# A streaming encoder layer on one core: output and down projections as products of fp16 pairs, scaled by whole-tensor powers of two

### Which function is being tuned?

```python
D_MODEL, W_A, W_B, D_FF = 1024, 512, 512, 2816

def branch_merge(x, oa, ob, gate_a, gate_b, subln_b, w_oa, w_ob, w_out):
    ...
    ya = oa.reshape(B, T, W_A) @ w_oa
    yb = ob.reshape(B, T, W_B) @ w_ob
    m = jax.nn.sigmoid(gate_a) * ya + jax.nn.sigmoid(gate_b) * yb
    return x + m @ w_out

def conv_ffn(x, prev_u, g_ffn, w_up, conv_w, conv_b, w_down):
    T = x.shape[1]
    u = rms_norm(x, g_ffn) @ w_up
    up = jnp.concatenate([prev_u, u], axis=1)
    c = conv_w[0] * up[:, :T] + conv_w[1] * up[:, 1:T + 1] + conv_w[2] * up[:, 2:T + 2] + conv_b
    a, b = jnp.split(c, 2, axis=-1)
    out = (jax.nn.silu(a) * b) @ w_down
    return x + out, up[:, -(CONV_W - 1):]
```

### What was edited?

The merged activations m, w_out, the gated products g and w_down become fp16 pairs under one power of two for each whole tensor. For w_out and w_down it comes from the maximum of the tensor; for m and g from bounds computed from maxima of their factors. All of w_oa, w_ob, w_out, w_up and w_down is therefore read once more before use, in pieces of 128 by 1024: 30 pieces by VectorE and 8 by ScalarE during three B units, 8 by VectorE in the merge, 14 by VectorE and 22 by ScalarE in the output projection. The maximum of each up-projection tile just before its split is gone. w_out is split during the merge and stays resident. The merge has two pairs of gate buffers. Some semaphores are shared (left out below).

```diff
+PEAKS_D = [(0, 0), (0, 1), (1, 0), (1, 1), (2, 0), (2, 1), (3, 1), (4, 1), (6, 0), (7, 0)]
+PEAKS_A = [(1, 0), (4, 1), (7, 1)]
+BRANCH_PIECES, OUT_PIECES, UP_PIECES, DOWN_PIECES = 8, 8, 44, 22
+UP_IN_MERGE = [1] * 8
+UP_IN_OUT = [3, 3, 3, 3, 2, 0, 0, 0]
+PEAK_UNITS = (4, 5, 6)
+UP_IN_UNITS = UP_PIECES - sum(UP_IN_MERGE) - sum(UP_IN_OUT)
+DOWN_IN_OUT = [3, 3, 3, 3, 3, 3, 2, 2]
...
+        if kind == "B":
+            for n, slot in enumerate(PEAKS_D):
+                slots.setdefault(slot, []).append(("PD", n))
+            for n, slot in enumerate(PEAKS_A):
+                slots.setdefault(slot, []).append(("PA", n))
...
-    w_f = [[sb3(f"wf_{'hl'[h]}{s}", [P, KB, P], F16)[:] for h in range(2)] for s in range(2)]
     s3m = ExitStack()
     sb3m, _ = alloc(s3m)
-    ms = [sb3m(f"m_{'hl'[h]}", [P, KB, T], F32R) for h in range(2)]
+    ms = [sb3m(f"m_{'hl'[h]}", [P, KB, T], F16) for h in range(2)]
+    wo_raw = [sb3m(f"wo_raw{i}", [P, D]) for i in range(2)]
+    wo_hl = [sb3m(f"wo_{'hl'[h]}", [P, KB, D], F16) for h in range(2)]
+    sb3m("o_pad", [P, 122144 - 120096 >> 2])
     s3o = ExitStack()
     sb3o, _ = alloc(s3o)
     os_ = [sb3o(f"o_{'hl'[h]}", [P, KB, T], F32R) for h in range(2)]
-    gates = [sb3o(f"gate{i}", [P, T]) for i in range(2)]
+    gates = [[sb3o(f"gate{x}{g}", [P, T]) for g in range(2)] for x in range(2)]
     mt = [[sb3o(f"m_{'ab'[g]}{x}", [P, 364]) for g in range(2)] for x in range(2)]
+    up_st = [sb3o(f"up_st{i}", [P, D]) for i in range(3)]
...
-    gsp = [sb5(f"g_{'hl'[h]}", [P, max(GROUPS), T], F32R) for h in range(2)]
+    sb5("ones_stay", [P, 2 * P])
+    gsp = [sb5(f"g_{'hl'[h]}", [P, max(GROUPS), T], F16) for h in range(2)]
+    sb5("wf_stays", [P, 4 * KB * P], F16)
...
+        def load_out(k):
+
+            if k >= 2:
+                sp.wait_ge(S["wol"], k - 1)
+            sp.dma_start(wo_raw[k % 2][:], wo_rows[k]).then_inc(S[f"wo_r{k % 2}"], 16)
+
+        def look_up(n):
+
+            slot = (n - UP_IN_UNITS) % 3
+            if n - 3 >= UP_IN_UNITS:
+                sp.wait_ge(S["pp_d"], BRANCH_PIECES + n - 2)
+            sp.dma_start(up_st[slot][:], up_flat[:, D * n:D * n + D]).then_inc(S[f"pp_s{slot}"], 16)
+
+        def look_down(n):
+
+            if n >= 3:
+                sp.wait_ge(S["pa_d"], OUT_PIECES + n - 2)
+            sp.dma_start(down_st[n % 3][:], down_flat[:, D * n:D * n + D]).then_inc(S[f"pa_s{n % 3}"], 16)
+
+        n_up, n_down = UP_IN_UNITS, 0
+        load_branch(0)
+        load_branch(1)
...
+        sp.wait_ge(S["ol_d"], UNITS)
+        for j in range(KB):
+            if j + 2 < KB:
+                load_branch(j + 2)
+            load_out(j)
+            for _ in range(UP_IN_MERGE[j]):
+                look_up(n_up)
+                n_up += 1
         up = w_up.rearrange("(k p) (h j c) -> j h p k c", p=P, c=P, h=2)
         dn = w_down.rearrange("(k p) (i s c) -> i s p k c", p=P, c=P, s=2)
-        for ng in GROUPS:
-            with sp.Fori(0, ng) as i:
+        base, f0 = 4, 0
+        for s in range(2):
+            sp.wait_ge(S["w3l"], 7 + s)
+            sp.dma_start(wraw3[s][:], up[0][s]).then_inc(S[f"w3_s{s}"], 16)
+        sp.wait_ge(S["m_l"], 3 * KB)
+        for fb in range(KB):
+            for _ in range(UP_IN_OUT[fb]):
+                look_up(n_up)
+                n_up += 1
+            for _ in range(DOWN_IN_OUT[fb]):
+                look_down(n_down)
+                n_down += 1
+        for gi, ng in enumerate(GROUPS):
...
+        def look(n):
+
+            if n == 0:
+                pool.wait_ge(S["dst_a"], 1)
+            if n >= 2:
+                pool.wait_ge(S["pp_d"], n - 1)
+            src = branch_flat[n // 4][:, D * (n % 4):D * (n % 4) + D] if n < BRANCH_PIECES else \
+                up_flat[:, D * (n - BRANCH_PIECES):D * (n - BRANCH_PIECES) + D]
+            pool.dma_start(branch_st[n % 2], src).then_inc(S[f"ld_r{n % 2}"], 16)
+
+        def look_out(n):
+
+            if n >= OUT_PIECES:
+                return
+            if n >= 1:
+                pool.wait_ge(S["pa_d"], n)
+            pool.dma_start(out_st, out_flat[:, D * n:D * n + D]).then_inc(S["pa_u"], 16)
...
+        def spread_max(out, part, n):
+
+            for j in range(n):
+                r = mm(out[:, P * j:P * j + P], part[:, j:j + 1].broadcast_to([P, P]), ident[:], True, True)
+            return r
+
         pe.wait_ge(S["o_d"], 108)
+        pe.wait_ge(S["bd_d"], 1)
+        spread_max(psO, m_part, 4).then_inc(S["bd_f"], 1)
         merge(0)
         with pe.Fori(1, 4) as i:
             merge(i)
...
-                split_product(banks[j % 2][:, 0:m], wsp3[fb % 2], ms, range(KB), slice(c0, c0 + m)).then_inc(S["wo_f"], 1)
+                split_product(banks[j % 2][:, 0:m], [w[:, :, P * fb:P * fb + P] for w in wo_hl], ms, range(KB),
+                              slice(c0, c0 + m)).then_inc(S["wo_f"], 1)
...
-                        split_product(ring_d[c][:, 0:m], wsp3[s], gsp, range(ng), slice(c0, c0 + m), 0, 3 * ng - 3)
-                        if not final and isinstance(i, int) and i == 3 and c == 1:
-                            spread_peaks(psT[:, s:s + 1], s, 2 * f0 + s + 2)
+                        split_product(ring_d[c][:, 0:m], w_f[s], gsp, range(ng), slice(c0, c0 + m), 0, 3 * ng - 3)
...
+                elif it[0] == "PA":
+                    n = 3 * (u - 4) + it[1]
+                    if n < OUT_PIECES:
+                        act.wait_ge(S["pa_u"], 16 * n + 16)
+                        act.activation(out_st, out_st, ACT.Abs, accum_out=pk_out[:, n:n + 1]).then_inc(S["pa_d"], 1)
...
+            act.wait_ge(S[f"wo_r{k % 2}"], 16 * (k // 2) + 16)
+            copy(wo_hl[0][:, k, :], wo_raw[k % 2][:], scale=wo_scale).then_inc(S["woh"], 1)
...
+            for _ in range(DOWN_IN_OUT[fb]):
+                act.wait_ge(S[f"pa_s{n_down % 3}"], 16 * (n_down // 3) + 16)
+                act.activation(down_st[n_down % 3][:], down_st[n_down % 3][:], ACT.Abs,
+                               accum_out=pk_down[:, n_down:n_down + 1]).then_inc(S["pa_d"], 1)
+                n_down += 1
...
-                copy(gsp[0][:, i, 0:T_P], ct[1][:, 0:T_P])
-                copy(gsp[0][:, i, T_P:T], ct[1][:, T_P + 2:TU - 2]).then_inc(S["gh_d"], 1)
+                copy(gsp[0][:, i, 0:T_P], ct[1][:, 0:T_P], scale=g_scale)
+                copy(gsp[0][:, i, T_P:T], ct[1][:, T_P + 2:TU - 2], scale=g_scale).then_inc(S["gh_d"], 1)
...
+        dve.wait_ge(S["bd_f"], 1)
+        link(dve.tensor_reduce(out=m_all[:, 0:4], in_=psO[:].rearrange("p (a b) -> p a b", b=P), axis=AX, op=ALU.max))
+        link(dve.tensor_scalar(m_all[:, 3:4], m_all[:, 3:4], math.sqrt(P), None, ALU.mult))
+        link(dve.tensor_tensor(m_all[:, 4:5], m_all[:, 0:1], o_top, ALU.mult))
+        link(dve.tensor_tensor(m_all[:, 5:6], m_all[:, 1:2], m_all[:, 3:4], ALU.mult))
+        link(dve.tensor_tensor(m_all[:, 6:7], m_all[:, 4:5], m_all[:, 5:6], ALU.add))
+        link(dve.tensor_scalar(m_all[:, 6:7], m_all[:, 6:7], float(W_A), None, ALU.mult))
+        link(dve.tensor_copy(m_all[:, 7:8], m_all[:, 2:3]))
+        power_of(m_top, m_sc, m_in, m_all[:, 6:8], "bs_d", 0, 14)
+        dve.tensor_scalar(ms_scale, m_sc[:, 0:1], 0.5, None, ALU.mult)
+        dve.tensor_scalar(wo_inv, m_in[:, 0:1], m_in[:, 1:2], None, ALU.mult).then_inc(S["bs_d"], 1)
+        dve.wait_ge(S["bs_d"], 4)
...
+            if k + 2 < KB:
+                w3_low(k % 2, k + 3)
+            dve.wait_ge(S["woh"], k + 1)
+            scaled_rest(wo_hl[1][:, k, :], wo_raw[k % 2][:], wo_scale, wo_hl[0][:, k, :]).then_inc(S["wol"], 1)
+            for _ in range(UP_IN_MERGE[k]):
+                look_up(n_up)
+                n_up += 1
...
-        def peak(s, loaded):
-
-            dve.wait_ge(S[f"w3_s{s}"], loaded)
-            dve.tensor_reduce(out=peak_b[:, s:s + 1], in_=wraw3[s][:].rearrange("p k c -> p (k c)"), axis=AX,
-                              op=ALU.max, apply_absolute_value=True).then_inc(S["fp_d"], 1)
...
-                dve.tensor_tensor(x1[:, fb, c0:c0 + m], banks[j % 2][:, 0:m], x_in[fb % 2][:, c0:c0 + m],
-                                  ALU.add).then_inc(S["x1_d"], 1)
+                    dve.wait_ge(S[f"ld_r{fb % 2}"], 8 * (BRANCH_PIECES + UP_IN_UNITS) + 16 * KB + 16 * (fb // 2 + 1))
+                dve.scalar_tensor_tensor(x1[:, fb, c0:c0 + m], banks[j % 2][:, 0:m], wo_inv, x_in[fb % 2][:, c0:c0 + m],
+                                         ALU.mult, ALU.add).then_inc(S["x1_d"], 1)
...
+            for _ in range(UP_IN_OUT[fb]):
+                look_up(n_up)
+                n_up += 1
+            if fb == 4:
+                dve.wait_ge(S["pp_d"], BRANCH_PIECES + UP_PIECES)
...
+                link(dve.tensor_reduce(out=u_all[:, 0:7], in_=psS[:, 0:7 * P].rearrange("p (a b) -> p a b", b=P), axis=AX,
+                                       op=ALU.max))
+                col = [u_all[:, i:i + 1] for i in range(10)]
+                link(dve.tensor_tensor(col[7], col[0], col[6], ALU.mult))
```

(100 more changed lines are left out.)

294 lines of the change are left out of this document (168 added, 126 removed).

### Where does the old version spend its time?

How to read it: one execution, slowest core, us unless ns; L and a number is a source line. 1 busy time by engine, 2 the same in 40 slices (tenths; PEclk the granted TensorE clock), 3 DMA queues, 4 the chain that set the end, 5 groups by cost and what they waited for, 6 DMA issues and landing times.

```text
span 1900.3 us, 31172 instructions
## 1 busy us (share of the span) xinstructions
PE 1776.8 (94%) x12029; PEld 1311.1 (69%) x12029; DVE 1134.2 (60%) x2345; ACT 777.2 (41%) x1326; POOL 104.4 (5%) x176
## 2 busy tenths in 40 slices
PE   5989999999999999986999989999999999999997
PEld 3556666666666565655999966668976679766797
DVE  6465656656475757667553487774257753477621
ACT  5546555565555655656212244441013321132311
POOL 3110101010010000000000000000000000000011
PEclk9989999999999999997999999999999999999999
DMA  6250607051313132212342201111111111111121
GB/s 189 85 162 15 182 1 195 1 137 60 93 59 92 59 82 69 56 62 80 106 136 93 80 23 56 44 55 45 44 45 44 44 49 40 45 52 47 42 86 47
DMA packets 151098, 137.93 MB, mean 73 GB/s; under 512 B 7800, under 2 KB 133858, under 8 KB 150992
## 3 DMA queue, kind: packets, MB, share of 16 engines
q1 hardware_dynamic: 134176, 78.29, 15.2%
q0 software_dynamic: 16816, 58.18, 9.6%
HBM read 109.24 MB, written 27.21 MB: 72 GB/s over the span
## 4 chain that ended last, share of the span: by engine, by line
PE 76%; DVE 8%; ACT 6%; issue 5%; DMA 4%; POOL 1%; DVEq 0%; SPq 0%; ACTq 0%; POOLq 0%
PE bank L747 42%; PE psS L747 16%; PE psO L747 11%; PE psT L963 2%; DMA cum_s<-c_scr 2%; DMA gate<-gate_scr 1%; ACT sc L1384 1%; DVE sc L1873 1%; PE psT L747 1%; ACT pT_h L1152 1%; DVE peak_w L1615 1%; PE bank L775 1%; DMA x_tm<-in_x_prompt 1%; DVE m_a L1980 0%; ACT k_tm L1152 0%
## 5 line engine op out<-in xcount | busy, mean ns | idle before, releaser
L747 PE MATMUL bank<-xn_hi,w_h 128*128 128x364 f16 (+1 forms) x984 | 315.8, 321 | 7.6 <-DVE xn_lo L1602 2.4
L747 PE MATMUL bank<-xn_lo,w_h 128*128 128x364 f16 (+1 forms) x984 | 315.2, 320 | 0.0
L747 PE MATMUL bank<-xn_hi,w_l 128*128 128x364 f16 (+1 forms) x984 | 314.9, 320 | 0.0
L747 PE MATMUL psS<-x_h,wf_l 128*128 128x364 f16 (+1 forms) x528 | 167.5, 317 | 0.0
L747 PE MATMUL psS<-x_h,wf_h 128*128 128x364 f16 (+1 forms) x528 | 167.5, 317 | 0.0
L747 PE MATMUL psS<-x_l,wf_h 128*128 128x364 f16 (+1 forms) x528 | 167.5, 317 | 0.0
L1520 ACT ACTIVATE ct<-u,vecs 128x1090 f32<-128x1090 f32 x44 | 57.1, 1297 | 259.0 <-DVE u L2097 233.4
L747 PEld LDWEIGHTS bank<-xn_hi,w_h 128*128 128x128 f16 x984 | 97.1, 99 | 70.8 <-issue 9.6
L747 PEld LDWEIGHTS bank<-xn_hi,w_l 128*128 128x128 f16 x984 | 97.1, 99 | 56.6 <-issue 1.8
L747 PEld LDWEIGHTS bank<-xn_lo,w_h 128*128 128x128 f16 x984 | 97.2, 99 | 49.5 <-issue 1.5
L1602 DVE SCALAR_TENSOR_TENSOR pT_l<-psT,pT_h 128x1024 f16<-128x1024 f32 (+8 forms) x72 | 54.4, 756 | 117.9 <-ACT pT_h L1152 117.7
(11 more groups left out here) (371 smaller groups left out, 4197.3 us busy)
## 6 DMA issues: line engine op xcount, KB each, us to landing
wraw<-in_w_up SPq DMA_DIRECT2D x44, 512.0 KB, 3.9
wraw<-in_w_in SPq DMA_DIRECT2D x41, 512.0 KB, 7.7
gate<-gate_scr POOLq DMA_DIRECT2D x16, 544.0 KB, 4.5
wraw<-in_w_down SPq DMA_DIRECT2D x16, 448.0 KB, 3.8
cum_s<-c_scr POOLq DMA_DIRECT2D x8, 544.0 KB, 8.5
x_scr<-xT POOLq DMA_DIRECT2D x8, 544.0 KB, 7.7
sqq<-rt_scr SPq DMA_DIRECT2D x16, 272.0 KB, 4.3
sqk<-rt_scr SPq DMA_DIRECT2D x16, 272.0 KB, 5.5
```

What stands on the lines that cost most here:

```text
L747: return pe.matmul(out, w, x, start=first, stop=last, **kw)
```

### How long did it take before?

| | us |
|---|---|
| median of three executions (lowest, highest) | 1899.43 (1897.86, 1902.49) |
| span of the profiled execution | 1900.3 |
| TensorE busy | 1776.8 (94%) |
| VectorE busy | 1134.2 (60%) |
| ScalarE busy | 777.2 (41%) |
| a stretch of the B units, 590 to 690 us: TensorE busy | 93.25 |
| merge, 902 to 1000 us: TensorE busy | 91.71 of 98 |
| output projection, 1000 to 1109 us: TensorE busy | 105.94 of 109 |
| norm, 1109 to 1139 us: longest pieces of the chain | VectorE rstd 6.86, x_l 5.05, wf_l 1.29, peak_b twice 1.13 |
| up and down groups, 1139 to 1900 us: TensorE busy | 739.93 of 761 |

### What was predicted before the run?

TensorE was taken to set the end wherever the change acts. From 1899.4 us, -21 - 7 - 3 + 4 + 5 gave 1877.4, with a little for the scale chains 1878 us; range 1868 to 1892 us.

### Faster or slower?

New time over old: 1.0119, so slower.

The changed kernel took 1922.12 us (median of four, 1921.59 to 1926.20), the kernel before 1900.96 us beside it (1897.86 to 1904.62): a ratio of 1.0119, 95% interval 1.0098 to 1.0140. It is slower by 1.2%; the forecast was 1878 us.

What follows compares the result with a forecast made beforehand.

Steps and rivals of the forecast that it cites:

- The down projection: Down projection: the cheaper fp16 form saves 13 ns a matmul over 1,584 matmuls, 21 us off.
- The output projection's own matmuls: Output projection: the cheaper fp16 form saves 13 ns on each of 576 matmuls, 7 us off.
- The peak reductions: Norm and up pairs: the peak reductions that leave them are worth about 3 us off.
- The extra readings in the attention units: Three B units: ten reductions each raise VectorE from 69 to about 80 us in 100; 4 us added in all.
- The output projection's waits: Output projection: loads at about 240 GB/s, above 195 before, and VectorE's reductions between evictions; 5 us lost.
- The merge: Merge: w_out's split fits; the second gate pair gives nothing, since 576 matmuls at 166 ns fill the stage.
- The strongest way to the other side: Loads capped at 195 GB/s: output projection 120 us, not 97; B units 6 us longer each; 1909 us; slower 0.06.

### Why was the prediction wrong?

The change made the kernel slower, 1922.1 for 1901.0 us, because reading five weight tensors once more for their maxima, in the places chosen, cost 50 us (30.5 in the attention units, 19.9 in the output projection) where the forecast allowed 9, against 27 us of gains. The readings are pieces of 128 by 1024, 0.5 MB each. The main cause lies in the attention units with the extra readings (three B units): the stretch became 30.5 us longer (361.9 for 331.4 us). The second is the output projection, 15.6 us longer (153.8 for 138.2 us with the norm).

- **The down projection: right in kind, a little too large.** The forecast took 21 us off for 1,584 matmuls at 13 ns; 18.1 us came. In the first two groups 7.2 and 6.2 us, as the form gives (157.4 and 152.4 ns for 168.1 and 165.2 ns a matmul); in the last 4.6 us, where transposes and VectorE's last additions stand between the matmuls. fp32r weights kept the weight load busy 84.23 of 85 us; that this was the pace is read from the trace, not tested alone.
- **The output projection's own matmuls: about as forecast.** 7 us were forecast. With ScalarE's order mended (below) the stage with the norm took 133.9 us for 138.2 in the kernel before, 4.3 us less: from the projection's first matmul to its last 99.3 us for 104.8, and the norm 1.2 us longer.
- **The peak reductions: 3 us that did not come.** The three up groups got 0.9 us shorter together, since the old reductions ran in VectorE's spare time. In the norm two of 1.13 us left the chain and the scale of w_down took their place (1.29 us in it).
- **The extra readings in the attention units: the step that failed.** The forecast priced them by VectorE's share of busy time, 69 to 80 us in 100, against 6 us that TensorE idled, and gave 4 us. They cost 30.5 us; by the traces about 13 of them are the same matmuls at a lower clock and 17 idle time of TensorE. With only 16 of 1024 columns loaded and whole reductions 18.0 us came back, with whole loads and reductions of 16 columns 9.8 us, and with both made small all but 3.8 us. The loads cost through a small transfer that everything waits for: the round trip of the square roots of q's and k's norms, which VectorE makes and which are stored to DRAM and loaded back (272 KB) before q and k can be normalised. Three pieces of 0.5 MB were issued in the very microsecond in which it began, and the load back took 12.4 us in the chain; from root to normalised q it was 18.7 us instead of 11.8, and TensorE waited 11.6 us in the three units behind it, where it had not waited before. A share of busy time over a stage says nothing of that; I had not looked for what small transfers lay in the unit. The granted clock was 0.93 for 1.00 in the first such unit, one of its falls right behind TensorE's wait of 5.4 us for the round trip. With eight, seven or five pieces a unit, none beside the round trip, the stretch took 341.5, 341.2 and 341.4 us, about 20 us less; with seven its mean clock was 0.97, as in the kernel before. So the dear pieces were the late ones, and the sixth to eighth early one cost nothing measurable.
- **The output projection's waits: 5 us forecast, about 20 found.** The forecast saw two causes, bandwidth (23 MB in 97 us, above any slice before) and VectorE's reductions between evictions. The first was wrong: with only the order of ScalarE's work changed the same bytes passed at 287 to 316 GB/s, TensorE was busy 12.00 of 12.00 us a block, and 20.1 us came back in the whole time (1902.0 us); by the traces 12.3 us of that stage had been idle time and 6.7 the same matmuls at a lower clock. What cost was an order, not an amount. In the changed kernel ScalarE took its maxima of w_down before it squared x1 (the output projection's sum with the residual input, whose squares the norm needs); SyncE issued those pieces behind the w_up pieces, whose buffers VectorE freed only at the end of its block. That closed a ring of about 17 us around a stage whose matmuls need 12. The highest rate of a slice was read as a ceiling, and it is only what had been asked for.
- **The merge: called worthless, worth 4 us.** The forecast said that 576 matmuls at 166 ns filled the stage already. It became 3.5 us shorter, and with one pair of buffers for the gates in place of two (and ScalarE squaring first) it was 4.5 us longer again (106.8 for 102.3 us; 1907.4 for 1902.0 us in the whole). The chain of the kernel before had five loads of gates in it, of 5.0 to 6.1 us each, and TensorE waited 3.3 us in five places for VectorE's products with the gates; I set them aside since TensorE was busy 94% of the stage, but 94% of 98 us leaves 6 us.
- **The strongest way to the other side** was priced at 1909 us and had the right places, a longer output projection and longer units. Its mechanism, loads that can't pass 195 GB/s, is refuted; and at 6% it was given far too little.

The sum of what was measured: -18.1 (down) - 3.5 (merge) - 0.9 (up) + 30.5 (units) + 15.6 (output projection, of which 4.3 gained and 19.9 lost) + 0.7 (ahead of it) = +24.3 us between the two profiled runs.

The idea itself is sound. With ScalarE squaring x1 before its other work, its maxima of w_down moved to the first up group, seven instead of ten pieces a unit, none near the round trip, and VectorE's maxima spread between the chunks of the output projection, the kernel took 1885.5 us, 0.9923 of the kernel before (0.9909 to 0.9937). With the pieces in the units made almost nothing, and so without valid scales, 1879.7 us were reached; the up group took all 22 pieces of w_down at no cost (156.1 us for 155.9).

The B units kept 9.8 us over the kernel before (341.2 for 331.4 us) in that best version, and the traces tell most of it. TensorE idled 43.1 us in the stretch for 35.4; its waits for the minimum of the scores that VectorE finds in each attention (smin) are 14.4 us for 9.3, and those for ScalarE's copy of v 4.1 for 2.1. With whole reductions and small loads the first is 13.3 us, with whole loads and small reductions 9.3 again, so it comes from the reductions early in the attention. What stays open is the clock: with all pieces almost nothing the stretch still took 3.8 us more at the idle time of the kernel before, and nothing that lowers the clock was tested by itself.

### What carries over to other kernels?

Before extra loads are put into a stage with idle DMA, find the small transfers in it on which the chain waits, a round trip through DRAM above all, and issue nothing large beside them; moved work must not land in front of the next such step either. When optional work joins an in-order queue, ask what stands behind it: here the same maxima cost 20 us in front of ScalarE's squares and nothing measurable behind them, and four in a row on VectorE cost 6 us that the same four between evictions did not. An average share of busy time, and the highest rate that a kernel happened to reach, bound nothing; the waits that a busy share of 94% leaves are the ones to look at.

### What did the runs show of the hardware?

- A broadcast load of 272 KB took about 5.5 us from issue to landing in the median of the kernel before, and 12.4, 11.2 and 8.7 us in the chain with three loads of 512 KB issued around it on another queue.
- The DMA engines gave 316 GB/s over a 12 us stretch, most of it in rows of 4 KB (share 0.86), where no 47 us slice of the kernel before is above 195 GB/s.
- In the first unit with most pieces the clock fell to 1.2 GHz at 577 us, behind 13 us in which TensorE was busy 9.66, and at 624.6 us, right behind an idle time of 5.4 us; a mean of 0.93 over 123 us went with 106.5 us of busy time for work that took 99.5 us at 1.00.
- With fp32r weights the weight load was busy 84.23 of 85 us (188 ns each) at 168 ns a matmul of 364 columns; with fp16 weights (98 ns a load, busy 48.69 of 78 us) the same matmuls came every 157 ns.
